# Row-reordering products, a resident weight group, and a half-split output product in a two-layer backbone

**Profile.** The page is one execution under the profiler, slowest core; times in us unless marked ns, Lnnn a source line. Parts: engine busy times, 40 slices in busy tenths (PEclk is TensorE's granted clock), DMA queues, the critical chain, the costliest instruction groups (busy, mean ns, idle before and its releaser), DMA issues.

```text
span 2712.5 us, 23250 instructions
## 1 busy us (share of the span) xinstructions
PE 1912.4 (71%) x7346; PEld 811.1 (30%) x7346; DVE 1686.8 (62%) x4224; ACT 387.6 (14%) x800; POOL 1678.7 (62%) x1542
## 2 busy tenths in 40 slices
PE   6999658787787866656666765668646986666556
PEld 2455532222353322222112211224542442221111
DVE  2333887667797776776444756553497966666641
ACT  1122112012131111000101111111112210101000
POOL 0000357777777777777555775773157776777775
PEclk9999879998878978887766787889767987777779
DMA  6473779999999999999999999996599999999999
GB/s 235 138 266 109 271 280 401 405 406 405 405 329 385 402 406 404 386 408 408 402 402 403 392 385 385 342 388 238 175 325 379 397 371 401 406 406 390 391 389 360
DMA packets 317705, 961.18 MB, mean 354 GB/s; under 512 B 30208, under 2 KB 65168, under 8 KB 317200
## 3 DMA queue, kind: packets, MB, share of 16 engines
q0 software_dynamic: 221184, 805.40, 76.3%
q1 hardware_dynamic: 92240, 146.34, 15.2%
q10 hardware_dynamic: 4160, 7.95, 0.8%
HBM read 958.53 MB, written 1.05 MB: 354 GB/s over the span
## 4 chain that ended last, share of the span: by engine, by line
POOL 27%; PE 25%; DMA 24%; DVE 12%; issue 11%; ACT 1%; SPq 0%; POOLq 0%; DVEq 0%; ACTq 0%
DMA v_rows<-in_peer_v,idx_turned 16%; POOL u_rows L465 14%; POOL v_rows L465 12%; PE ps L897 8%; DVE u_rows L1757 5%; PE ps L612 4%; DMA u_rows<-in_peer_u,idx 4%; PE ps L824 3%; PE ps L863 1%; PE ps L512 1%; DMA u_rows<-in_peer_v,idx_turned 1%; DMA wring<-in_mod_w 1%; PE ps L523 1%; DMA h<-in_peer_v,idx_turned 1%; PE ps L650 1%
## 5 line engine op out<-in xcount | busy, mean ns | idle before, releaser
L465 POOL DMA_INDIRECT u_rows<-in_peer_u,idx x768 | 853.5, 1111 | 677.4 <-DVE idx L1686 376.2
L1757 DVE CUSTOM_DVE_ANT_0 u_rows<-u_rows,h 128x1024 f32<-128x1024 f32 x768 | 930.6, 1224 | 538.6 <-DMA u_rows<-in_peer_u,idx 529.1
L897 PE MATMUL ps<-v_rows,spread_w 128*32 128x512 f32 x2636 | 849.8, 773 | 518.9 <-DMA v_rows<-in_peer_v,idx_turned 472.4
L465 POOL DMA_INDIRECT v_rows<-in_peer_v,idx_turned x659 | 708.8, 1075 | 307.4 <-issue 166.8
L897 PEld LDWEIGHTS ps<-v_rows,spread_w 128*32 128x32 f32 x2636 | 165.7, 127 | 1043.8 <-issue 1024.3
L612 PE MATMUL ps<-wring,arena 128*128 128x512 f32 x528 | 250.9, 624 | 13.3 <-DVE arena L1268 8.1
L863 PE MATMUL ps<-arena,wring 128*128 128x256 f32 (+1 forms) x1024 | 202.0, 357 | 4.9 <-ACT h L1128 2.7
L863 PEld LDWEIGHTS ps<-arena,wring 128*128 128x128 f32 x1024 | 173.4, 214 | 59.6 <-issue 37.9
L612 PEld LDWEIGHTS ps<-wring,arena 128*128 128x128 f32 x528 | 100.9, 199 | 165.5 <-issue 151.7
L512 PE MATMUL ps<-table,arena 128*128 128x128 f32 x432 | 80.8, 316 | 75.3 <-ACT arena L948 31.7
L523 PE MATMUL ps<-wring,silu_c 128*32 128x512 f32 x384 | 107.4, 742 | 9.1 <-DMA wring<-in_mod_w 9.1
(11 more groups left out here) (219 smaller groups left out, 1891.9 us busy)
## 6 DMA issues: line engine op xcount, KB each, us to landing
wring<-in_mod_w SPq DMA_DIRECT2D x96, 512.0 KB, 8.1
wring<-in_peer_w_q SPq DMA_DIRECT2D x64, 512.0 KB, 10.4
wring<-in_ab_w_in SPq DMA_DIRECT2D x56, 512.0 KB, 6.1
wring<-in_swa_w_in SPq DMA_DIRECT2D x28, 512.0 KB, 10.0
u_rows<-in_peer_u,idx POOLq DMA_INDIRECT x768, 9.5
v_rows<-in_peer_v,idx_turned POOLq DMA_INDIRECT x659, 10.1
wring<-in_ab_w_out SPq DMA_DIRECT2D x16, 512.0 KB, 4.8
wring<-in_swa_w_out SPq DMA_DIRECT2D x16, 512.0 KB, 8.6
```

The costliest lines, as they stand in the source:

```text
L465: nc.gpsimd.indirect_dma_start(out=rows, out_offset=None, in_=table, in_offset=bass.IndirectOffsetOnAxis(ap=index, axis=0)).then_inc(lande ...
L897: mm = nc.tensor.matmul(PS[32 * q:32 * q + 32, 6 + e, :], spread_w[:, s // PAIR % 2, 32 * c:32 * c + 32], v_buffer(v_place(x)[0])[:, e * 5 ...
L1757: nc.vector.tensor_tensor_reduce(UB[:, slot % NU, :], UB[:, slot % NU, :], H2[:, g // 8 % 3, :], 1.0, 0.0, ALU.mult, ALU.add, av_[:, 0, g ...
```

**Starting point.**

| what | value |
|---|---|
| times of the three runs | 2800.37, 2801.62, 2831.72 us |
| median | 2801.62 us |
| span of the profiled execution (its own time isn't listed apart) | 2712.5 us |
| TensorE matmul busy (PE) | 1912.4 us, 71% |
| VectorE busy (DVE) | 1686.8 us, 62% |
| ScalarE busy (ACT) | 387.6 us, 14% |
| GpSimd busy (POOL) | 1678.7 us, 62% |
| DMA moved | 961.18 MB, mean 354 GB/s |
| gathers of `u` and `v` rows (queue 0) | 805.40 MB, 76.3% of 16 engines' span |
| weights and tables (queue 1) | 146.34 MB, 15.2% |

**Task.**

```python
q = (h @ w_q).reshape(B, T, 8, 2, 128)
s = einsum('bthpd,hpnd->bthpn', q, sub_keys)
s1, i1 = top_k(s[..., 0, :], 16); s2, i2 = top_k(s[..., 1, :], 16)
...                                    # top 16 of the 256 sums per head -> idx, gate
act = gelu(einsum('td,ted->te', h, u[idx]))
out = einsum('te,ted->td', gate * act, v[idx])
```

**Change tried.** Three parts. In `prep`, the products with the permutation that give rows (`H2`) move from between the column products to a place behind the second score step (`hp == 2`), into other banks, and that second score step goes ahead of the third query product. In the weight list, group 2 (keys and values) of the first layer-1 projection stays in the ring and also serves the next projection, which no longer loads it. In pass 2, half 0 of the output product of column block 0 goes into the last step of `attn_late`, ahead of that step's value product, that of column block 1 behind it, and both halves 1 follow; the weight blocks are listed in that order.

```diff
+        KV_GROUP = 2
 ...
+                if (j, g) == (3, KV_GROUP):
+                    continue
                 last = max(u for u in range(u0, u1) if UNITS[u][1] == g)
+                if (j, g) == (2, KV_GROUP):
+                    last = U_OF[3][0]
 ...
+            if p == 2:
+                blocks[-8:] = blocks[-8:-6] + blocks[-4:-2] + blocks[-6:-4] + blocks[-2:]
 ...
+        place.update({("in", 3, KV_GROUP, half, part): place["in", 2, KV_GROUP, half, part] for half in range(2) for part in range(2)})
 ...
-        READY = [1 + 4 * len(tl) + 5 for _, tl in PASS]
+        READY = [1 + 2 * len(tl) + 5 for _, tl in PASS]
+        ROWS_TURNED = [4 * t0 + 2 * len(tl) + 2 * (e + 1) for (_, tl), t0 in zip(PASS, T_OF) for e in range(len(tl))]
 ...
+            def out_turn(q):
+                pe.wait_ge(at_o, LAST_I[2] - 2 + 2 * q)
+                for c in range(4):
+                    mm = turn(PS[:, 2 + q, c * P:(c + 1) * P], O[:, 0, (4 * q + c) * P:(4 * q + c + 1) * P])
+                mm.then_inc(op_tr, 1)
+
+            def out_part(u, half):
+                pe.wait_ge(op_ev, 2 * T_OF[2] + half + 1)
+                for k in range(4):
+                    if k % 2 == 0:
+                        w = w_wait(pe, ("out", 2, u, half, k // 2))
+                    mm = nc.tensor.matmul(PS[:, u, :], HT[:, 4 * half + k, 0:P], w[:, k % 2, :], start=half + k == 0, stop=half + k == 4)
+                mm.then_inc((op_half, op_mm)[half], 1)
+
+            def out_rest():
+                yield
+                out_part(1, 0)
+                out_turn(1)
 ...
+                for u in range(2):
+                    out_part(u, 1)
 ...
             def attn_late():
 ...
+                        if g == 3:
+                            out_turn(0)
+                            out_part(0, 0)
                         pe.wait_ge(at_pT, m + 1)
 ...
             def prep(p):
-                for n in range(4 * nt):
-                    t, q = t0 + n // 4, n // 2 % 2
+                for n in range(2 * nt):
+                    t, q = t0 + n // 2, n % 2
 ...
-                    if n % 2 == 0:
-                        for c in range(4):
-                            mm = nc.tensor.matmul(PS[:, 2 + n % 2, c * P:(c + 1) * P],
-                                                  H2[:, t % 3, (4 * q + c) * P:(4 * q + c + 1) * P], perm, start=True, stop=True)
-                    else:
-                        mm = nc.tensor.matmul(PS[:, 2 + n % 2, :], perm, H2[:, t % 3, q * 512:(q + 1) * 512], start=True, stop=True)
+                    for c in range(4):
+                        mm = nc.tensor.matmul(PS[:, 2 + n % 2, c * P:(c + 1) * P],
+                                              H2[:, t % 3, (4 * q + c) * P:(4 * q + c + 1) * P], perm, start=True, stop=True)
 ...
+                def turned_rows():
+                    for n in range(2 * nt):
+                        t, q = t0 + n // 2, n % 2
+                        if n >= 2:
+                            pe.wait_ge(n2_ev, 4 * t0 + 2 * nt + n - 1)
+                        nc.tensor.matmul(PS[:, 4 + n % 2, :], perm, H2[:, t % 3, q * 512:(q + 1) * 512], start=True, stop=True).then_inc(n2_tr, 1)
+
                 for hp in range(17):
+                    if hp == 2:
+                        scores(1)
+                        turned_rows()
+                    if hp == 5:
+                        pe.wait_ge(n2_ev, 4 * (t0 + nt))
 ...
-                    if hp >= 1:
+                    if hp >= 1 and hp != 2:
+                        scores(hp - 1)
 ...
-            for _ in chain(norm1(4), proj(4), attn_late(), outp(2)):
+            for _ in chain(norm1(4), proj(4), attn_late(), out_rest()):
 ...
             def gathers(T0, T1_, steps):        # VectorE
-                        v.wait_ge(n2_ev, 4 * (slot // S1 + 1))
+                        v.wait_ge(n2_ev, ROWS_TURNED[slot // S1])
```

More of the change, by code:

```diff
@@ L349, in c_prep @@
             nt = len(PASS[p][1])
-            return [2.5] + [0.5] * (4 * nt) + [1.95 * nt] * 16 + [0.5]
+            return [2.5] + [0.5] * (2 * nt) + [1.95 * nt] * 16 + [0.5]
         def table_of(*parts):
@@ L671, in attn @@
                     yield
+            def out_turn(q):
[14 more added lines that the diff above has]
+                out_turn(1)
+                for _ in range(2):
+                    yield
+                for u in range(2):
+                    out_part(u, 1)
+                    for _ in range(2):
+                        yield
             def attn_late():
@@ L843, in prep, with scores @@
                         pe.wait_ge(n2_ev, 4 * t0 + n - 1)
-                    if n % 2 == 0:
-                        for c in range(4):
-                            mm = nc.tensor.matmul(PS[:, 2 + n % 2, c * P:(c + 1) * P],
-                                                  H2[:, t % 3, (4 * q + c) * P:(4 * q + c + 1) * P], perm, start=True, stop=True)
-                    else:
-                        mm = nc.tensor.matmul(PS[:, 2 + n % 2, :], perm, H2[:, t % 3, q * 512:(q + 1) * 512], start=True, stop=True)
+                    for c in range(4):
+                        mm = nc.tensor.matmul(PS[:, 2 + n % 2, c * P:(c + 1) * P],
+                                              H2[:, t % 3, (4 * q + c) * P:(4 * q + c + 1) * P], perm, start=True, stop=True)
                     mm.then_inc(n2_tr, 1)
                     yield
-                pe.wait_ge(n2_ev, 4 * (t0 + nt))
+                pe.wait_ge(n2_ev, 4 * t0 + 2 * nt)
                 pe.wait_ge(sk_in, 16 * min(p + 1, 3))
                 lo = (tl[0] % 2) * P
-                for hp in range(17):
+                def scores(m):
+                    pe.wait_ge(pq_ev, 16 * p + m + 1)
+                    if m >= 2:
+                        pe.wait_ge(tp_done, 16 * p + m - 1)
+                    apart = p == 0 and m in HELD
+                    if apart and m - 2 in HELD:
+                        pe.wait_ge(held, m - 2 - HELD[0] + 1)
+                    for e in range(nt):
+                        mm = nc.tensor.matmul(PS[:, (4 if apart and e else 2) + m % 2, e * P:(e + 1) * P], QTB[:, m % 2, e * P:(e + 1) * P],
+                                              SK[:, m, :], start=True, stop=True)
+                    mm.then_inc(ps_mm, 1)
+                def turned_rows():
[4 more added lines that the diff above has]
+                        nc.tensor.matmul(PS[:, 4 + n % 2, :], perm, H2[:, t % 3, q * 512:(q + 1) * 512], start=True, stop=True).then_inc(n2_tr, 1)
+                for hp in range(17):
+                    if hp == 2:
[3 more added lines that the diff above has]
+                        pe.wait_ge(n2_ev, 4 * (t0 + nt))
                     if hp < 16:
@@ L1119, in prep @@
                 yield
-                for n in range(4 * nt):
-                    e, q = n // 4, n // 2 % 2
-                    t = tl[e]
+                for n in range(2 * nt):
+                    t, q = tl[n // 2], n % 2
                     act.wait_ge(n2_tr, 4 * t0 + n + 1)
[L1124 to L1129, removed]
+                    nc.scalar.activation(HT[:, 4 * q:4 * q + 4, (t % 2) * P:(t % 2 + 1) * P],
+                                         PS[:, 2 + n % 2, :].rearrange("p (c n) -> p c n", c=4), ACT.Copy).then_inc(n2_ev, 1)
                     yield
                 for hp in range(17):
+                    if hp == 2:
+                        for n in range(2 * nt):
+                            act.wait_ge(n2_tr, 4 * t0 + 2 * nt + n + 1)
+                            nc.scalar.activation(H2[:, (t0 + n // 2) % 3, n % 2 * 512:(n % 2 + 1) * 512], PS[:, 4 + n % 2, :], ACT.Copy)\
+                              .then_inc(n2_ev, 1)
                     if hp < 16:
```

**Estimate beforehand.** It took the lead-ins to be bound by engines working in turn, the gather stretches by DMA at about 400 GB/s. Its terms, 4 + 2 + 1.7 + 1 + 3 = 11.7 us less, gave 2790 us, between 2776 and 2804.

**After the run.** About level: a run takes 0.48% less time than it did.

| what | before | after |
|---|---|---|
| median of 22 runs each | 2817.22 us | 2802.61 us |
| lowest and highest | 2800.37, 2831.72 us | 2790.32, 2817.83 us |
| ratio after to before, with its 95% interval | | 0.9952 [0.9935, 0.9969] |
| profiled execution: its own time, its span | span 2712.5 us | 2794.41 us, span 2792.5 us |
| weights and tables (queue 1) | 146.34 MB | 144.25 MB |

The kernel became faster by 0.48%, about 13.5 us of 2817.22 (8.7 to 18.3 by the interval). The two spans say the opposite.

A forecast was written before the change was run, and what follows sets the result against it.

The forecast's parts named there:

- Output product in halves: Pass 2 lead-in: half of the output product, 7.8 us, runs ahead of the second attention half; 4 us counted as gained.
- the delayed last value product: Pass 2 lead-in: the early half output product delays the last value product, one reason to count 4 us, not 7.8.
- Row products out of the way in pass 2: Pass 2 lead-in: two row products, 1.71 and 0.94 us, leave the path, part coming back; 2 us gained.
- Pass 0: row products out of the way: Pass 0 lead-in: two row products, 0.86 us each, leave the path; 1.7 us gained.
- the second score step ahead of a query product: Pass 0 lead-in: the second score no longer waits for a query product of 3.46 us; 1 us gained.
- The row products, moved to run while VectorE routes: Pass 2 lead-in: they run again while VectorE routes, ahead of the first gathered row, and should be hidden.
- Kept weights: Weight loads: four of 28 loads of 512 KB go, 2.1 MB, some 5 us at 400 GB/s; 3 us counted.
- The rival: Gather stretches: held ring delays query weights, two waits of 10.0 us against 8.7 us gained, about 2813 us; no separate chance.

**Why the prediction was right in direction and wrong in sizes.**

The main cause of the gain is the two lead-ins, in which no gather runs and nearly every step is waited for. With both lead-in changes alone, and the weights loaded as before, the kernel's ratio was 0.9966 [0.9939, 0.9993], and the stages of the traces add up to 6.9 us less. A saving on weight traffic estimated at 5.1 us lies beside it. Together that is 12.0 us; measured were 13.5 us (8.7 to 18.3).

Two steps of the forecast failed. It started its sum from 2801.62 us, where the kernel before takes 2817.22 us, so that its 2790 us asked for 27.2 us, twice what came. And it sized the output product in halves at 4 us, which measured 1.9 us. That the sum of the terms, 11.7 us, lies near the measured 13.5 us is in part luck: the output product gave 2.1 us less than forecast, and the kept weights, by the estimate, 2.1 us more.

Term by term, each as forecast and as measured:

- *Output product in halves, 4 us.* This term missed: 1.9 us. From the first half of the attention output to the end of the output product, 22.88 us became 20.94 us. The forecast took TensorE to be idle for most of the 6.35 us between the start of the last value product and the output product. It was busy for 3.94 of them, at a granted clock of 0.50 to 0.52, so that only 2.41 us were free. The forecast saw that the early half would meet the low clock, and set its cost too low. The first eight instructions took 6.23 us at a granted clock of 0.59; with six small products added that kept TensorE busy ahead of them they took 3.47 us at 1.00, and the stretch fell from 20.94 to 18.17 us. The other reason that the forecast named, the delayed last value product, hardly costs: with that product put first the stretch was still 20.44 us, in one trace. The Trainium skill's page "TensorE: Matmul & The Clock Gate", section "What's actually happening", says that the array's clock is gated down by default and that activity releases it. By that rule these traces agree: 1.00 behind 4.58 us of work in 4.60, 0.59 behind 2.78 in 4.90. One stretch of another run doesn't fit it: the clock was 0.53 over 14 us of which TensorE was busy for 13.35.
- *Row products out of the way in pass 2, 2 us.* The stage from norm to routed index fell by 2.98 us (21.14 to 18.16), of which some 0.3 us is the earlier second score step. The forecast took off a part because the query products would start at the low clock. They didn't: the column products ran at 0.50 for 3.77 us, and the query products behind them took 3.84 us, as before. But 0.86 us came back behind the routed index, where the first `u` row was waited for longer: it took 5.32 us to land instead of 4.46. From the routed index to the first `u` product, all four traces with the new lead-ins took 5.57 to 6.38 us, and the four without 4.56 to 4.85 us; why stays open.
- *Pass 0: row products out of the way, 1.7 us, and the second score step ahead of a query product, 1 us.* Measured 2.88 us (25.16 to 22.28), and 1.28 us with the lead-in changes alone, whose column products met the low clock (3.66 us at 0.54, against 2.07 us at 1.00). The top values of the first score step, 2.9 us, are what the earlier second score now waits for, as forecast.
- *The row products, moved to run while VectorE routes, should be hidden there.* So it was: in pass 2 they ended at 1985.8 us, and the first `u` product, which reads them, began at 1998.66 us.
- *Kept weights, 3 us.* The forecast cut 5 us to 3 because the gathers are also paced by GpSimd and by free buffers. A run speaks against that discount: with half of each load of layer 1's modulation weights left out, 12.58 MB less in the first gather stretch, the kernel took 30.7 us less, 2.4 us a megabyte. It comes to 5.1 us (3.6 to 6.7) for 2.1 MB, as an estimate; with the kept weights alone the ratio was 1.0001 [0.9971, 1.003], too wide to tell 5 us, 3 us and nothing apart, so this term isn't shown by itself.
- *The rival, TensorE waiting for weights because four of the five ring buffers are held.* It didn't come: with the weights kept and nothing else changed, TensorE waited 2.5 us for weights of that matrix at the projections' line, against 2.4 us before.

The largest miss is in the time itself. The sum, 11.7 us, was taken from 2801.62 us, the median of three runs; over 22 runs the kernel before takes 2817.22 us, 15.6 us more. Two later sets of the same kernel had medians of 2813.89 us (25 runs) and 2811.23 us (13 runs). So 2790 us lies 27.2 us under 2817.22 us, twice the 13.5 us that the change brought. The time measured, 2802.61 us, falls inside the range, but near its upper end. The three times, 2800.37, 2801.62 and 2831.72 us, showed a spread larger than the whole sum, and the forecast took their median without a margin for it.

**What to carry to other kernels.**

Where a kernel has a stretch bound by transfers and a lead-in in which engines work in turn, price the two apart: bytes in the first, links of the chain in the second. Work that is pulled forward into a gap of TensorE is paid at the clock that the gap leaves, here 6.23 us for a piece that takes 3.47 us, so the engine has to be kept at work up to it. With gains of half a per cent, compare stages in traces, and first find out how far one kernel differs from itself.

**What the runs showed of the hardware that was not expected.**

One kernel, traced twice, spanned 2712.5 and 2799.3 us with nearly equal engine work; the DMA engines moved 385 against 375 GB/s in the first gather stretch and 383 against 364 in the second. The seven later traces, of this kernel and of changed ones, spanned 2777.8 to 2801.3 us.

TensorE's clock in unchanged code differs from execution to execution. From the last addition of the first gather stretch to the first half of the late attention took 34.44 us in the first trace of the kernel before and 40.08 us in the kernel with the lead-in changes alone. There the granted clock over much of the late attention was 0.53, close to the lower of the two levels (1.2 GHz), although TensorE was busy for 13.35 of 14 us:

```profile
1939.00:1953.00 14.00, 13.35 (x67) 10.22 (x66) 6.68 (x37) 6.00 (x29) 0.00 (x0) 0.53 0.18 67
```

So busy time in a stretch doesn't foretell the clock by itself; what the runs show is only that filling the gap ahead of one product kept it up. In the trace of the whole change, a like stretch of the late attention, with 68 matmul instructions (the first x in a row) against 67, ran at 1.00:

```profile
1935.00:1946.00 11.00, 8.29 (x68) 6.20 (x68) 7.42 (x38) 7.33 (x33) 0.00 (x0) 1.00 0.30 108
```
